# Pooling size by size with refilled pads and two homes for the differences, seven modulation buffers, the first pass in thirds, and a normalising operand read from PSUM

**Profiler page.** How to read it: one execution, slowest core, us unless ns; L and a number is a source line. 1 busy time by engine, 2 the same in 40 slices (tenths; PEclk the granted TensorE clock), 3 DMA queues, 4 the chain that set the end, 5 groups by cost and what they waited for, 6 DMA issues and landing times.

```text
span 817.6 us, 11913 instructions; the slowest of 8 cores (804.6 to 817.6 us)
## 1 busy us (share of the span) xinstructions
PE 601.9 (74%) x4664; PEld 393.7 (48%) x4664; DVE 452.8 (55%) x667; ACT 221.8 (27%) x448; POOL 355.7 (44%) x460
## 2 busy tenths in 40 slices
PE   2654487788889899999666707885857186998694
PEld 0010144455778688888533405653536175543241
DVE  6978494955422455542182858499639969300104
ACT  3560434453730111101011134132242423210011
POOL 1004755747498000000679249957889980000000
PEclk9995579999999999999787867897978598999798
DMA  8979878976326777665979876788977435858871
GB/s 250 321 223 289 254 259 242 291 227 198 113 57 169 222 233 211 216 196 112 204 216 252 246 213 155 181 250 260 269 192 218 169 86 160 298 192 222 274 247 51
DMA packets 75202, 172.45 MB, mean 211 GB/s; under 512 B 9701, under 2 KB 30437, under 8 KB 74249
## 3 DMA queue, kind: packets, MB, share of 16 engines
q1 hardware_dynamic: 52346, 138.97, 57.2%
q10 hardware_dynamic: 21248, 27.28, 12.4%
q0 software_dynamic: 1552, 5.44, 2.0%
HBM read 154.74 MB, written 12.71 MB: 205 GB/s over the span
## 4 chain that ended last, share of the span: by engine, by line
PE 35%; DMA 20%; POOL 16%; DVE 14%; ACTq 5%; issue 4%; ACT 3%; SPq 3%; DVEq 0%; POOLq 0%
PE ps L488 6%; POOL hz L1542 6%; PE ps L489 6%; PE ps L490 5%; PE ps L640 5%; DMA BT<-in_b_rows 5%; DMA pd_scr<-pdif 5%; PE ps L604 4%; DMA w<-in_out_w 3%; ACTq L955 3%; POOL pdif L1545 3%; DMA gate_w<-in_ada_gate 3%; POOL pdif L1551 2%; SPq L335 2%; DMA u_scr<-ust 2%
## 5 line engine op out<-in xcount | busy, mean ns | idle before, releaser
L488 PE MATMUL ps<-h,w_hi 128*128 128x512 f32 (+1 forms) x384 | 144.3, 376 | 9.1 <-DVE w_lo L1221 6.2
L489 PE MATMUL ps<-h,w_hi 128*128 128x512 f32 (+1 forms) x384 | 139.9, 364 | 0.0
L490 PE MATMUL ps<-h,w_lo 128*128 128x512 f32 (+1 forms) x384 | 138.6, 361 | 0.0
L1618 POOL TENSOR_TENSOR TG<-BT,PT 128x512 f32<-128x512 f32 x32 | 43.1, 1346 | 180.2 <-DMA BT<-in_b_rows 176.8
L677 PE MATMUL ps<-X,E 128*128 128x160 f32 x256 | 51.0, 367 | 60.0 <-POOLq L1623 35.5
L488 PEld LDWEIGHTS ps<-h,w_hi 128*128 128x128 f32 x384 | 74.4, 194 | 40.2 <-issue 22.7
L677 PEld LDWEIGHTS ps<-X,E 128*128 128x128 f32 x256 | 47.9, 243 | 67.4 <-issue 52.6
L490 PEld LDWEIGHTS ps<-h,w_lo 128*128 128x128 f32 x384 | 74.1, 193 | 11.8
L489 PEld LDWEIGHTS ps<-h,w_hi 128*128 128x128 f32 x384 | 74.5, 194 | 10.5
L594 PE MATMUL ps<-w,h_own 128*128 128x512 f32 x128 | 63.4, 638 | 18.7 <-DMA w<-in_w_z 18.7
L521 PE MATMUL ps<-ada_buf,cs 128*2 128x256 f32 x512 | 47.9, 473 | 38.6 <-DMA ada_buf<-in_ada_mod 32.9
(11 more groups left out here) (267 smaller groups left out, 1070.7 us busy)
## 6 DMA issues: line engine op xcount, KB each, us to landing
ada_buf<-in_ada_mod SPq DMA_DIRECT2D x64, 512.0 KB, 7.6
gate_w<-in_ada_gate SPq DMA_DIRECT2D x32, 512.0 KB, 5.2
w<-in_w_z SPq DMA_DIRECT2D x32, 512.0 KB
w<-in_out_w SPq DMA_DIRECT2D x32, 512.0 KB
x_in<-in_xT SPq DMA_DIRECT2D x8, 1280.0 KB, 18.5
w<-in_w_pool SPq DMA_DIRECT2D x16, 512.0 KB
w<-in_glu_w SPq DMA_DIRECT2D x16, 512.0 KB
PT<-p_scr ACTq DMA_DIRECT2D x14, 512.0 KB
```

What stands on the lines that cost most here:

```text
L488: pe.matmul(dst, wh, ah, start=start, stop=False, skip_group_check=True)
L489: pe.matmul(dst, wh, al, start=False, stop=False, skip_group_check=True)
L490: return pe.matmul(dst, wl, ah, start=False, stop=stop, skip_group_check=True)
L1618: TT(t0, bt, pt[:, 0:1, :].broadcast_to([128, 2, GQ * 64]), ALU.mult)
```

**Timings so far.**

| what | before |
|---|---|
| median of 3 runs | 823.7 us (821.5 to 826.81) |
| profiled execution: its own time | 819.38 us |
| profiled execution: span of the slowest core | 817.6 us (the cores: 804.6 to 817.6) |
| TensorE (PE) busy | 601.9 us, 74% |
| VectorE (DVE) busy | 452.8 us, 55% |
| GpSimd (POOL) busy | 355.7 us, 44% |
| ScalarE (ACT) busy | 221.8 us, 27% |
| HBM read and written | 154.74 MB, 12.71 MB: 205 GB/s over the span |

**Reference program.**

```python
shift, scale, gate = jnp.split(jax.nn.silu(c) @ ada_w + ada_b, 3, axis=-1)      # modulation
h = _rmsnorm(x, norm_g) * (1.0 + scale[:, None]) + shift[:, None]
...
proj = h @ in_w                       # 2048 x 4096: pool | ssm | z
u_pool, u_ssm, z = ...
grid = u_pool.reshape(bsz, rows, GRID_W, POOL_WIDTH)
pool_out = _pool_mix(grid, pool_w, pool_scale, (1, 2))   # box means 2/4/8/16 minus token, per-group linear
hs_f, hs_b = _s5_scan(u_ssm, ...), _s5_scan(u_ssm, ..., reverse)
...
branch = jnp.concatenate([pool_out, ssm_out], axis=-1) * jax.nn.silu(z)
x = x + gate[:, None] * (branch @ out_w)
return _rmsnorm(x, final_g)
```

**Change tried.** The four window sizes of a group are handed from VectorE to GpSimd one by one (smallest first), and the pads are refilled one by one as GpSimd has read them. The differences lie in two homes (group 1 in the second); ScalarE issues their stores, in two halves each, instead of GpSimd. The ring of modulation buffers has seven places for n < 16, five for n < 48, then four. The first pass runs one step (k, m) behind every modulation step from n = 28 on (before: three of four from n = 25 on). `rstd_bc` is gone: VectorE multiplies x by the PSUM bank in which TensorE spread the reciprocal root; all 16 rows are normalised before the first subtraction.

```diff
-        pdif = p1("pdif", [128, len(WINDOWS), 4, OWN])
+        pdif = [[p1(f"pdif0_{h}", [128, 2, 4, OWN]) for h in range(2)]]
...
+        pdif.append([in_row(9 + h)(f"pdif1_{h}", [128, 2, 4, OWN]) for h in range(2)])
+        PD_AT = (0, 1, 0, 0)
...
-        ada_buf = [nc.alloc_sbuf_tensor_at(f"ada_buf{i}", [128, 4, 256], f32, offset=hi_row(KT - 4 + i)) for i in range(4)]
-        rstd_bc = nc.alloc_sbuf_tensor_at("rstd_bc", [128, TOK], f32, offset=hi_row(11))
+        ADA_ROWS = [KT - 4 + i for i in range(4)] + [8, 0, 1]
+        ada_buf = [nc.alloc_sbuf_tensor_at(f"ada_buf{i}", [128, 4, 256], f32, offset=hi_row(r)) for i, r in enumerate(ADA_ROWS)]
...
-        STEP_N = 25
+        STEP_N = 28
...
+            room = range(7 if n < KT else 5 if n < 3 * KT else 4)
...
-                    if n >= 4:
-                        sp.wait_ge(sm("ada_used"), n - 3)
-                    sp.dma_start(ada_buf[n % 4][:, :, :], a["ada_mod"][b, k]).then_inc(sm(f"ada_loaded{n % 4}"), 16)
+                    if n == ADA_AT.index(4):
+                        sp.wait_ge(sm("lanes_laid"), 1)
+                    if n == ADA_AT.index(5):
+                        sp.wait_ge(sm("ss_done"), KT)
+                    if ADA_HAD[n] >= 0:
+                        sp.wait_ge(sm("ada_used"), ADA_HAD[n] + 1)
+                    sp.dma_start(ada_buf[ADA_AT[n]][:, :, :], a["ada_mod"][b, k]).then_inc(sm(f"ada_loaded{ADA_AT[n]}"), 16)
...
+            def first_pass(past):
+                if past == 0:
+                    pe.wait_ge(sm("x_normalized"), 1)
+                    pe.wait_ge(sm("pT_evicted"), 4)
+                if past >= 0:
+                    u_steps1(past // M1, past % M1)
...
-                    if past >= 0 and past % 4 < M1:
-                        u_steps1(past // 4, past % 4)
+                    if k > 0 or b == 0:
+                        first_pass(n - STEP_N)
...
-            for q in range(4):
-                e = act.activation(rstd_bc[:, TOK // 4 * q:TOK // 4 * (q + 1)], ps[:, 1 + q, 0:TOK // 4], ACT.Copy)
-            e.then_inc(sm("rstd_evicted"), 1)
...
+                    if k % 4 == 0:
+                        for h in range(2):
+                            act.dma_start(pd_scr[:, 2 * h:2 * h + 2, k:k + 4, :], pdif[PD_AT[b]][h][:, :, :, :]) \
+                                .then_inc(sm(f"pd_stored{PD_AT[b]}"), 16)
...
-                    e = TT(x_in[:, 2 * k + 1, :], x_in[:, 2 * k + 1, :], rstd_bc[:, :], ALU.mult)
+                    x = x_in[:, 2 * k + 1, :].rearrange("p (q c) -> p q c", q=4)
+                    e = TT(x, x, ps[:, 1:5, 0:TOK // 4], ALU.mult)
...
             normalize(0, 4)
             vertical(0)
             normalize(4, 8)
+            vertical(1)
+            normalize(8, KT)
+            dve.sem_inc(sm("x_normalized"), 1)
             difference(0)
-            vertical(1)
             for b in range(4):
...
-                    if b < 2:
-                        normalize(k + 8, k + 9)
...
             for i in range(4):
-                gp.wait_ge(sm("v_ready"), i + 1)
-                if i > 0:
-                    gp.wait_ge(sm("pd_stored"), 16 * i)
-                for j, w in reversed(list(enumerate(WINDOWS))):
+                if i == 2:
+                    gp.wait_ge(sm("pd_stored0"), 32)
+                if i == 3:
+                    gp.wait_ge(sm("pd_stored0"), 32 * 2)
+                for j, w in enumerate(WINDOWS):
+                    gp.wait_ge(sm("v_ready"), len(WINDOWS) * i + j + 1)
...
-                store_differences(i)
```

More of the change, by code:

```diff
@@ L289, in hybrid_block, with pd_stored @@
         ADA = slice(0, 256)
+        ADA_AT, ADA_TURN, ADA_HAD = [], [], []
+        for n in range(4 * KT):
+            room = range(7 if n < KT else 5 if n < 3 * KT else 4)
+            last = [max([m for m in range(n) if ADA_AT[m] == i], default=i - 8) for i in room]
+            i = min(room, key=lambda r: last[r])
+            ADA_AT.append(i)
+            ADA_TURN.append(ADA_AT.count(i))
+            ADA_HAD.append(last[i])
         U_DMAS = 16 * 2 * GQ
+        def pd_stored(engine):
+            engine.wait_ge(sm("pd_stored0"), 32 * 3)
+            engine.wait_ge(sm("pd_stored1"), 32)
         def u_bank(m):
@@ L314, in w1_load @@
                 sp.dma_start(w_raw1[j % 3][:, :, :], a["w_ssm1"][j]).then_inc(sm(f"w1_loaded{j % 3}"), 16)
-            w1_at = {8: 0, 14: 1, 20: 2, 36: 3, 44: 4, 52: 5, 60: 6}
+            w1_at = {8: 0, 14: 1, 20: 2, 40: 3, 46: 4, 52: 5, 58: 6}
             for b in range(4):
@@ L353, in _ @@
                         if n == 0:
-                            sp.wait_ge(sm("pd_stored"), 16 * 4)
+                            pd_stored(sp)
                             sp.wait_ge(sm("u_stored1"), U_DMAS)
@@ L516, in _ @@
                     n = KT * b + k
-                    pe.wait_ge(sm(f"ada_loaded{n % 4}"), 16 * (n // 4 + 1))
                     if k == 0 and b > 0:
+                        first_pass(n - STEP_N)
                         pe.wait_ge(sm("mod_ready"), b)
+                    pe.wait_ge(sm(f"ada_loaded{ADA_AT[n]}"), 16 * ADA_TURN[n])
                     for q in range(4):
-                        mm = pe.matmul(ps[32 * q:32 * q + 2, 7, ADA], cs[:, k, :], ada_buf[n % 4][:, q, :],
+                        mm = pe.matmul(ps[32 * q:32 * q + 2, 7, ADA], cs[:, k, :], ada_buf[ADA_AT[n]][:, q, :],
                                        start=k == 0, stop=k == KT - 1)
                     mm.then_inc(sm("ada_used"), 1)
-                    if n == 1:
+                    if n == 4:
                         spread_rms()
-                    if n == 5:
+                    if n == 6:
                         turn_tables()
[L528 to L531, removed]
-                    if past >= 0 and past % 4 < M1:
-                        u_steps1(past // 4, past % 4)
+                    if k > 0 or b == 0:
+                        first_pass(n - STEP_N)
                 pe.wait_ge(sm("ada_row_ready"), 4 * (b + 1))
@@ L539, in _ @@
                 mm.then_inc(sm("mod_done"), 1)
-            for k in range((4 * KT - STEP_N + 3) // 4, KT):
-                for m in range(M1):
-                    u_steps1(k, m)
+            for past in range(4 * KT - STEP_N, M1 * KT):
+                first_pass(past)
             def gate_sum(c):
@@ L802, in _ @@
                 act.dma_start(wt_scr[:, SG // 2 * i:SG // 2 * (i + 1), :, :], WT_first[i][:, :, :, :]).then_inc(sm("wt_stored"), 16)
-            act.wait_ge(sm("rstd_spread"), 1)
-            for q in range(4):
-                e = act.activation(rstd_bc[:, TOK // 4 * q:TOK // 4 * (q + 1)], ps[:, 1 + q, 0:TOK // 4], ACT.Copy)
-            e.then_inc(sm("rstd_evicted"), 1)
             for r in range(4):
@@ L845, in _ @@
                         act.wait_ge(sm("wt_stored"), 16 * 2)
+                    if k == 9:
+                        act.wait_ge(sm("pd_stored1"), 32)
                     if k == 4:
@@ L1227, in _ @@
             lanes()
+            dve.sem_inc(sm("lanes_laid"), 1)
             v, r, t = (nrm[n][:, :] for n in ("v", "r", "t"))
@@ L1242, in vertical, with pad_free @@
                 pad = pads
[L1243 to L1246, removed]
+                def pad_free(j):
+                    if i == 0 and j == 0:
+                        dve.wait_ge(sm("pads_zeroed"), 1)
+                    if i > 0:
+                        dve.wait_ge(sm("pad_read"), len(WINDOWS) * (i - 1) + j + 1)
                 run = v_run[:, :, :]
@@ L1265, in vertical @@
                 own0, own1 = row(2 * NOTH), row(2 * NOTH + 1)
+                pad_free(0)
                 TT(summed(0, 1), own0, own1, ALU.add)
                 link(before(summed(0, 0), 1, own0))
+                dve.sem_inc(sm("v_ready"), 1)
                 link(before(run, 1, summed(0, 1)))
+                pad_free(1)
                 before(summed(1, 0), 2, run)
                 link(after(summed(1, 1), 0, run))
+                dve.sem_inc(sm("v_ready"), 1)
                 link(after(run, 0, summed(1, 0)))
@@ L1273, in vertical @@
                 link(after(run, 1, run))
+                pad_free(2)
                 before(summed(2, 0), 4, run)
                 link(after(summed(2, 1), 2, run))
+                dve.sem_inc(sm("v_ready"), 1)
                 link(after(run, 2, summed(2, 0)))
@@ L1280, in vertical @@
                     link(after(run, p, run))
+                pad_free(3)
                 before(summed(3, 0), 8, run)
@@ L1286, in difference @@
                 dve.wait_ge(sm("pooled"), i + 1)
-                d = pdif[:, :, :, :].rearrange("p w k t -> p k w t")
                 own = x_in[:, 8 * i + 1:8 * i + 8:2, OWN0:]
-                TT(d, d, own.unsqueeze(2).broadcast_to([128, 4, len(WINDOWS), OWN]), ALU.subtract).then_inc(sm("dif_ready"), 1)
+                for part in pdif[PD_AT[i]]:
+                    d = part[:, :, :, :].rearrange("p w k t -> p k w t")
```

(31 more changed lines are left out.)

**Effect.** About level: a run takes 0.49% more time than it did.

The kernel became slower by half a per cent: median 829.44 us against 825.01 us before in the same comparison (17 runs each), ratio 1.0049 with a 95% interval of 1.0025 to 1.0073. The profiled execution's span is 827.4 us (its slowest core is core 1; before it was core 0, 817.6 us). No gain of the forecast size came, and the small change that did come went the other way.

The account below looks back on a forecast made before the run. With pooling no longer binding, the modulation stream was taken to bind. An earlier last h group (5 us) plus recovered `ada_buf` waits (10 us) gave 15 us, nearly all carried to the end: 809 us, range 797 to 821.

Parts of the forecast that it names:

- the modulation stream: Modulation steps on TensorE in the first 240 us, just behind pooling; predicted to bind after the change, 10 us recovered.
- the forecast gain: Over the first pass: 5 us plus 10 us, 15 us in sum, nearly all carried to the kernel's end.
- The pooling chain: Slowest of three chains in the first 240 us; about 37 us of stores leave it, ending it near 170.
- that saves 5 us: Last h group, modulation stream unmoved: starts about 4 us after 202 instead of at 211, saving 5 us.
- VectorE has slack for that: Before the first subtraction: normalising all 16 rows first delays it some 6 us, which VectorE can absorb.
- A third of the 32.9 us: TensorE's waits for `ada_buf`: deeper ring and dense interleave, 12 steps left behind the stream instead of 18, return 10 us.
- A cheaper operand: VectorE's normalising, 31.0 us before the change: may get shorter; no size given.
- The strongest way to the other side: Stores on ScalarE's queue and deeper ring slow modulation, late first h, lower clock: no gain, about 827 us; no separate chance.

**Why the prediction was wrong.**

The main cause of the measured outcome: VectorE reaches the first subtraction 18.6 us later than before (111.9 instead of 93.3 us), because the change puts the second group's row sums (18.7 us) and eight more rows of normalising (11.3 us) ahead of it. Until the subtraction no h may be made, so TensorE stands 13.4 us at modulation step n = 28 (mean of the 8 cores; 13.3 on the profiled slowest one). The steps are done in order, so the modulation stream stands behind it: from 120 to 140 us the DMA engines of the changed kernel are only 57% busy, at 145 GB/s, where they were 83% busy at 248 GB/s.

```profile
120.00:140.00 20.00, 15.78 (x117) 9.65 (x116) 9.31 (x12) 7.85 (x19) 13.81 (x9) 1.00 0.83 248
```

```profile
100.00:120.00 20.00, 4.33 (x34) 0.83 (x27) 16.27 (x13) 5.71 (x8) 9.58 (x6) 0.50 0.71 234
120.00:140.00 20.00, 20.00 (x130) 13.34 (x132) 15.06 (x18) 16.34 (x29) 4.22 (x4) 0.92 0.57 145
```

(First the kernel before, core 0, then two lines of the changed kernel, core 1: window, us; busy us of TensorE, of its weight loads, of VectorE, ScalarE and GpSimd; granted clock; DMA share; GB/s.) With the row sums alone moved behind the first subtraction the wait fell to 7.6 us (mean of the cores), the first pass was over at 233.8 us instead of 239.3, and the kernel's ratio to before went from 1.0049 (1.0025 to 1.0073) to 0.9964 (0.9906 to 1.0022).

That run takes the loss away, but the forecast gain does not appear: the first pass then ends 1.7 us earlier than before the change, not 15. Two more things stand in the way; the traces show both, and no run took either away. First, from its first step of the first pass to the last modulation step TensorE itself is full in the changed kernel: busy 85.8 of 88.2 us at a granted clock of 0.97, with 2.1 us of waits for `ada_buf` (before the change 82.1 of 94.7 us at 0.90, with 5.6 us; means of the 8 cores). The change puts 36 steps of the first pass into that stretch instead of 30, some 2.4 us for each together with its modulation step. Second, behind the last modulation step TensorE has no such steps left to fill the time until the last group's h comes. On every core of the changed kernel it stands 7.3 us (before: 1.1 us in the mean), the granted clock then falls, and the last twelve steps take 22.0 us instead of 19.7. The stretch of 7 us in which they begin, before (core 0) and after (core 1):

```profile
216.00:223.00 7.00, 6.86 (x34) 5.86 (x35) 3.62 (x4) 7.00 (x10) 2.56 (x6) 1.00 0.09 26
```

```profile
216.00:223.00 7.00, 6.55 (x20) 5.39 (x21) 3.87 (x4) 7.00 (x10) 4.87 (x9) 0.57 0.04 12
```

Point by point:

- "The pooling chain is the slowest, the stores between its groups are 37 us, and its last subtraction at 208.82 sets the end of the first pass about 27 us later." The order of events was right, but the subtraction bound less than that: TensorE still had steps of the first pass to do and waited only 1.1 us (mean) for the h that it released.
- "That chain should then end near 170 and bind no more." It no longer bound, but the last subtraction still started at 200.0 us (mean of the cores), not 170. The third group's hand-over waited 22.4 us for VectorE, and the fourth group still waited 17.2 us for a store, as it shares its home with the third and ScalarE issues that store only once the group's modulation has come.
- "With the modulation stream unmoved, the last group's h would start 4 us after its end instead of at 211 us; that saves 5 us." The h did start 5.2 us after the last modulation step began, but the first pass ended 32.1 us after that beginning instead of 33.5: 1.4 us, not 5. The rest went into the wait of 7.3 us and the twelve slower steps behind it.
- "The first subtraction comes some 6 us later; VectorE has slack for that." This is the step that failed: 18.6 us, not 6. The forecast counted eight rows of normalising but left out the row sums of the second group, which the diff moves ahead too; they take 9.4 us with GpSimd idle and took 18.7 us here. VectorE's slack ahead of the first subtraction had been one wait of 12.96 us for GpSimd, less than what the change moved there. And the late subtraction was not followed on to n = 28.
- "A third of the 32.9 us of waits for `ada_buf` comes back, 10 us." This step was mis-sized too. Core 0, on which the 32.9 us had been read, waited longest of all; over the 8 cores the mean fell from 25.9 to 22.5 us, 3.4 us, while the waits for h rose by 13.4 us. None of it showed in the stream's end: with the sums moved behind the subtraction the last modulation step started at 202.0 us, just as before the change. With four buffers instead of seven TensorE came 2.9 us later to n = 28 and found h still missing.
- "A cheaper operand may help the 31.0 us of normalising." It did: 22.6 us, 1.48 us a row instead of 1.97. With the operand in SBUF again, and half of the rows normalised between the h steps, the first pass was over 3.9 us later than with the change.
- "The strongest way to the other side: the stream slows, the first h comes late, a tighter first pass gets a lower clock; 827 us." The late h was named there but not priced. The lower clock hardly shows over the whole (granted clock of the slowest core 0.873 against 0.877), but from the last modulation step to the end of the first pass it was 0.85 instead of 1.00 (means of the 8 cores). The stream did not slow down by itself: with the sums moved it ended when it did before the change. That the time came out near 827 us is no proof of that path.

The lengthening of the sums beside GpSimd is shown: the same three sums take 1.53 us together when GpSimd is idle and 3.71 us beside it, and with the hand-over by sizes undone the third group's sums fell from 14 to 9.6 us and the first group's from 14.2 to 9.7 us. The normalising with one operand in PSUM kept its 1.41 us a row (11.27 us for eight) while GpSimd was at work, where with both in SBUF a row took up to 3.67 us. The Trainium skill, page "SBUF — State Buffer", section "Who interferes with whom", states that a VectorE instruction with two SBUF inputs contends with a GpSimd instruction that reads SBUF, and that one with at most one SBUF input, outside the two-port modes, does not. The trace agrees with both halves: two inputs in SBUF stretch, one in PSUM does not.

Moving the sums further back is no cure: behind the second low part of h the first pass began at 105.8 us without a wait, but TensorE then waited 13.8 us for h of k = 4 (core 2), and the first pass was over at 241.7 us. What stays open is what the deeper ring brings where no wait for h follows: with four buffers instead of seven the first pass ended 0.5 us later, but in a kernel where that wait swallowed the 2.9 us that the seven were ahead. Nor was a kernel run without any wait at n = 28; if all of its 13.4 us came back and nothing else moved, the pass would end near 226 us, 9.6 us earlier than before the change (an estimate), still less than the 15 us forecast. The two homes, the stores on ScalarE's queue and the first pass in thirds were not tried one by one.

**What to carry to other kernels.**

When a change takes waits off one chain, follow the in-order queue of every engine that feeds it: write down what now stands ahead of the first instruction that releases the others, and price it beside what its neighbour will be doing, not by its time when that neighbour idled. An engine's slack before a release is only worth something as long as nothing is moved ahead of that release. Where one engine takes turns between two streams, a stall on one of them stops the transfers of the other as soon as its ring is full. And when a wait is to be given back, look whether the engine that waits has time to spare behind it: steps packed more densely into a stretch make it longer, and leave nothing to fill the time behind it.

**What the runs showed of the hardware.**

That handing work over earlier can lengthen the giver's own work was not expected in this size: VectorE's sums of 128x256 elements took 0.48 to 0.51 us with GpSimd idle and up to 2.58 us with GpSimd at work, so that a group's 9.4 us became 14 to 18.7 us. A multiply of 128x1280 elements with one operand in PSUM stayed between 1.41 and 1.49 us at the same time. TensorE was at the 1.2 GHz level ahead of n = 28 before the change (granted clock 0.50 from 66 to 112 us) and after it (0.50 from 66 to 80 and from 100 to 119.4 us), so the wait did not bring that level about; it lasted through the wait. The first step of the first pass behind it ran its 512-column matmuls at 0.43 us intervals, against 0.23 us in the next, and with its modulation step took 4.05 us against 2.48 us, an estimated 1.6 us lost on that core. Behind the second wait the clock did fall: TensorE stood for 7.3 us, the granted clock was 1.00 from 202 to 209 us and 0.57 from 216 to 223 us, and the first pass's last twelve steps took 2.3 us longer than before the change, where it stayed at 1.00.
